# Fewer, larger gathers of old keys, and output stores and table loads moved within one DMA queue

## The diff under test

Two DMAs into `keys_old` gather three sequences each, one after the load of unit 4 and one after the load of unit 12, where before six of 768 KB stood after the loads of units 4, 7, 10, 13, 16 and 19. The load of the two bias tables and of window k1 moves from before the load of unit 38 (XFIRST + 2) to behind it. The stores of V, of the convolution state and of the copied state move from behind window n = 5 to between window n = 2 and window n = 3. Nothing that is computed changes.

```diff
--- before.py
+++ after.py
@@ -382,8 +382,6 @@
         return 3 if any(key_tile(*sample_slot(s + 3, pos)) >= 0 for pos in range(3)) else 4
     PIECES_AT = {u: 1 for u in (*range(NT, 3 * NT, 2), 11, 15, 19, 23, *range(3 * NT, XFIRST), XFIRST, XFIRST + 1)}
 
-    GATHER_AT = {SLOTS + 3 * b: b for b in range(AHEAD)}
-
     def pieces_until(u):
         return sum(n for v, n in PIECES_AT.items() if v < u)
 
@@ -506,19 +504,17 @@
             for a in range(OLD // P):
                 load(dst[:, a, :], rows.rearrange("(g r) n -> g r n", r=16)[a * 32:(a + 1) * 32, 0:4, :], name, (n, a))
 
-        def gather_old(b):
-
-            if b:
-                sp.wait_ge(*at("gathered", b - 1))
-            rows = A["cache_win_k"][0, b].rearrange("s h d -> s (h d)").rearrange("(g r) n -> g r n", r=16)
-            load(A["keys_old"][b].rearrange("(g r) n -> g r n", r=4), rows[0:OLD // 4, 0:4, :], "gathered", b)
+        def gather_old(b0, b1):
+
+            rows = A["cache_win_k"][0, b0:b1].rearrange("b (g r) h d -> b g r (h d)", r=16)
+            load(A["keys_old"][b0:b1].rearrange("b (g r) n -> b g r n", r=4), rows[:, 0:OLD // 4, 0:4, :], "gathered", b0)
 
         def turn_keys(p):
 
             b, k = divmod(p, AT)
             if p >= 2:
                 sp.wait_ge(*at(f"planes{p % 2}", (p - 2, 1, 1)))
-            if k == 0 and b == AHEAD - 1:
+            if k == 0 and b % 3 == 0:
                 sp.wait_ge(*at("gathered", b))
             t, name = HALVES[p % 2], f"turned{p % 2}"
             cols = slice(2 * P * k, 2 * P * (k + 1))
@@ -560,16 +556,11 @@
             weight(g + 1)
         p = 0
         for u in range(SLOTS, XFIRST + SLOTS - 1):
-            if u == XFIRST + 2:
-                assert p == PIECES + 2
-                for i in range(2):
-                    sp.wait_ge(*at(f"kept{i}", PIECES - 2 + i))
-                load(wt[:, :], A["prompt_bias"], "tables", "p")
-                load(ws[:, :], A["sample_bias"], "tables", "s")
-                window(1)
             weight(u)
-            if u in GATHER_AT:
-                gather_old(GATHER_AT[u])
+            if u == SLOTS:
+                gather_old(0, 3)
+            if u == NT + 4:
+                gather_old(3, 6)
             for _ in range(PIECES_AT.get(u, 0)):
                 key_stream(p)
                 p += 1
@@ -583,11 +574,27 @@
                 for i in range(2):
                     load(stage_u[:, i, :], A["state_conv"].rearrange("a b t c -> (a b t) c")[i * 120:(i + 1) * 120, :], "states", ("u", i))
 
+        for p in range(p, PIECES + 2):
+            key_stream(p)
+        for i in range(2):
+            sp.wait_ge(*at(f"kept{i}", PIECES - 2 + i))
+        load(wt[:, :], A["prompt_bias"], "tables", "p")
+        load(ws[:, :], A["sample_bias"], "tables", "s")
+        window(1)
         sp.wait_ge(*at("unit", LAST_IN))
         window(0)
         sp.wait_ge(*at("csq_used", 2 * CH - 1))
         sp.wait_ge(*at("cn", (CONV_ORDER[CH - 1], CT - 1)))
         window(2)
+        sp.wait_ge(*at("ztok", ("v", AT - 1, 2)))
+        for t in range(TT):
+            sp.dma_start(O["win_v_p"][0, 0, t * P:(t + 1) * P].rearrange("s h d -> s (h d)"), V[:, t, :]).then_inc(*mark("v_out", t, 16))
+        sp.dma_start(O["win_v_s"][0].rearrange("b t h d -> (b t) (h d)"), V[0:NS, TT, :]).then_inc(*mark("v_out", TT, 16))
+        sp.wait_ge(*at("cst", 1))
+        sp.dma_start(O["conv_p"][0, 0], cst[0][0:PAD, :]).then_inc(*mark("cst_out", "p", 16))
+        for b in range(BD):
+            sp.dma_start(O["conv_s"][0, b, PAD - TD:PAD, :], cst[1][b * TD:(b + 1) * TD, :]).then_inc(*mark("cst_out", b, 16))
+        sp.dma_start(O["conv_s"][0, :, 0:PAD - TD, :], A["state_conv"][0, :, TD:PAD, :]).then_inc(*mark("out", "cs", 16))
         for n in range(len(cached), 2 * BD):
             kind, b = ORDER_W[n - len(cached)]
             if kind == "k":
@@ -595,16 +602,6 @@
             else:
                 sp.wait_ge(*at("spv", b))
             window(n)
-            if n == 5:
-                sp.wait_ge(*at("ztok", ("v", AT - 1, 2)))
-                for t in range(TT):
-                    sp.dma_start(O["win_v_p"][0, 0, t * P:(t + 1) * P].rearrange("s h d -> s (h d)"), V[:, t, :]).then_inc(*mark("v_out", t, 16))
-                sp.dma_start(O["win_v_s"][0].rearrange("b t h d -> (b t) (h d)"), V[0:NS, TT, :]).then_inc(*mark("v_out", TT, 16))
-                sp.wait_ge(*at("cst", 1))
-                sp.dma_start(O["conv_p"][0, 0], cst[0][0:PAD, :]).then_inc(*mark("cst_out", "p", 16))
-                for i in range(BD):
-                    sp.dma_start(O["conv_s"][0, i, PAD - TD:PAD, :], cst[1][i * TD:(i + 1) * TD, :]).then_inc(*mark("cst_out", i, 16))
-                sp.dma_start(O["conv_s"][0, :, 0:PAD - TD, :], A["state_conv"][0, :, TD:PAD, :]).then_inc(*mark("out", "cs", 16))
         for e in range(2):
             sp.wait_ge(*at("ptr", (LAST_P2, parts_of(STEPS[LAST_P2][0]) - 1, e)))
         weight(XFIRST + SLOTS - 1)
```

## The program it belongs to

```python
DIL_CONFIGS = ((128, 1), (512, 4), (2048, 16))
KEYS_PER_BRANCH = 128

def dilated_branch_sample(q, kc, vc, dil):
    # q: (Bd,T,H,Dh); kc, vc: window buffer then new rows
    T = q.shape[1]
    wb = kc.shape[1] - T
    j = jnp.arange(KEYS_PER_BRANCH + 1)
    idx = wb + jnp.arange(T)[:, None] - dil * j[None, :]
    valid = idx >= 0
    idxc = jnp.maximum(idx, 0)
    kg = kc[:, idxc]
    vg = vc[:, idxc]
    s = jnp.einsum("bthd,btjhd->bthj", q, kg).astype(jnp.float32) * (HEAD_DIM ** -0.5)
    s = jnp.where(valid[None, :, None, :], s, -jnp.inf)
    m = jnp.max(s, axis=-1, keepdims=True)
    p = jnp.exp(s - m)
    den = jnp.sum(p, axis=-1, keepdims=True)
    o = jnp.einsum("bthj,btjhd->bthd", (p / den).astype(vc.dtype), vg)
    return o, (m + jnp.log(den))[..., 0]

def trunk_layer(x, is_prompt, win_k, win_v, conv_ctx, ffn_ctx, mem_k, mem_v, p):
    h = rms_norm(x, p["g_pre_mix"])
    q, k, v, a, gate = jnp.split(h @ p["w_in"], ...)
    # sample group: attention over the cached window and the new rows
    kc = jnp.concatenate([win_k, k], axis=1)
    vc = jnp.concatenate([win_v, v], axis=1)
    ...
    u_ctx = jnp.concatenate([conv_ctx, a * jax.nn.sigmoid(gate)], axis=1)
    new_conv = u_ctx[:, -(CONV_KERNEL - 1):]
    ...  # output projection, cross-attention, gated ConvFFN
    return x, k, v, new_conv, new_ffn
```

## Baseline

| what | us |
|---|---|
| median of 3 runs (lowest to highest) | 1746.06 (1744.73 to 1753.39) |
| the profiled execution, its own time | 1746.06 |
| its span in the trace | 1744.3 |
| TensorE (PE) busy | 1688.0 (97%) |
| VectorE (DVE) busy | 1112.6 (64%) |
| ScalarE (ACT) busy | 914.3 (52%) |
| 75 to 90 us: PE busy, share of the DMA engines busy | 15.00 of 15, 0.80 |
| 366 to 383 us: PE busy, DVE busy | 13.45 and 16.37 of 17 |
| 600 to 700 us: PE busy | 100.00 of 100 |

### One profiled run, no edit

How to read it: one execution, slowest core, us unless ns; L and a number is a source line. 1 busy time by engine, 2 the same in 40 slices (tenths; PEclk the granted TensorE clock), 3 DMA queues, 4 the chain that set the end, 5 groups by cost and what they waited for, 6 DMA issues and landing times.

```text
span 1744.3 us, 29781 instructions
## 1 busy us (share of the span) xinstructions
PE 1688.0 (97%) x11750; PEld 1576.6 (90%) x11750; DVE 1112.6 (64%) x2055; ACT 914.3 (52%) x1673; POOL 2.2 (0%) x12
## 2 busy tenths in 40 slices
PE   7999999989999999999998999999999999999998
PEld 7999999845669999888778999999999999999998
DVE  5489998777665776435457767644676534676533
ACT  7534434755666675545455555444545433555433
POOL 0000000000000000000000000000000000000000
PEclk9999999999999999999999999999999999999999
DMA  9899967495215645443533444444445444445443
GB/s 284 197 248 217 239 169 164 157 323 223 86 56 166 187 139 164 146 133 110 177 95 104 122 121 137 138 133 142 135 138 157 139 136 144 135 134 154 139 138 100
DMA packets 400672, 271.44 MB, mean 156 GB/s; under 512 B 54251, under 2 KB 374881, under 8 KB 399183
## 3 DMA queue, kind: packets, MB, share of 16 engines
q1 hardware_dynamic: 395688, 260.72, 51.9%
q10 hardware_dynamic: 4847, 8.83, 1.5%
HBM read 225.40 MB, written 27.23 MB: 145 GB/s over the span
## 4 chain that ended last, share of the span: by engine, by line
PE 79%; DVE 7%; ACT 5%; DMA 4%; issue 3%; SPq 1%; ACTq 1%; DVEq 0%
PE bank L1344 74%; PE bank L1341 5%; DMA raw<-in_w_in_dram 1%; ACT whi L702 1%; ACT WORDS L823 1%; DVE C L1957 1%; DMA raw<-in_w_mv_dram 1%; DVE wlo L1970 1%; ACT wide L716 1%; DVE cv L1957 1%; DVE Pp L1961 1%; DMA cached<-in_cache_win_v_dram 0%; DVE Y L1957 0%; DMA cached_t<-keys_turned 0%; DVE RSCF L2093 0%
## 5 line engine op out<-in xcount | busy, mean ns | idle before, releaser
L1344 PE MATMUL bank<-op_hi,whi 128*128 128x352 f32 x1632 | 538.8, 330 | 5.1 <-DVE wlo L1970 2.9
L1970 DVE TENSOR_TENSOR wlo<-raw,whi 128x1024 fp32r<-128x1024 f32 (+1 forms) x312 | 374.3, 1201 | 261.0 <-ACT whi L702 260.4
L1344 PE MATMUL bank<-op_hi,wlo 128*128 128x352 f32 x1632 | 524.6, 321 | 0.0
L1344 PE MATMUL bank<-op_lo,whi 128*128 128x352 f32 x1632 | 523.8, 321 | 0.0
L702 ACT ACTIVATE whi<-raw 128x1024 fp32r<-128x1024 f32 (+1 forms) x312 | 325.2, 1043 | 318.8 <-DMA raw<-in_w_down_dram 95.6
L1344 PEld LDWEIGHTS bank<-op_hi,whi 128*128 128x128 f32 x1632 | 306.9, 188 | 14.8 <-issue 10.1
L1344 PEld LDWEIGHTS bank<-op_lo,whi 128*128 128x128 f32 x1632 | 307.9, 189 | 0.6
L1344 PEld LDWEIGHTS bank<-op_hi,wlo 128*128 128x128 f32 x1632 | 306.6, 188 | 0.0
L1344 PE MATMUL bank<-fhi,whi 128*128 128x352 f32 x528 | 171.2, 324 | 0.0
L1344 PE MATMUL bank<-fhi,wlo 128*128 128x352 f32 x528 | 170.7, 323 | 0.0
L1344 PE MATMUL bank<-h1hi,whi 128*128 128x352 f32 x480 | 159.9, 333 | 3.4 <-DVE wlo L1970 3.4
(11 more groups left out here) (290 smaller groups left out, 2274.7 us busy)
## 6 DMA issues: line engine op xcount, KB each, us to landing
raw<-in_w_up_dram SPq DMA_DIRECT2D x132, 512.0 KB, 3.8
raw<-in_w_down_dram SPq DMA_DIRECT2D x48, 512.0 KB, 4.1
raw<-in_w_out_dram SPq DMA_DIRECT2D x24, 512.0 KB, 4.3
raw<-in_w_xq_dram SPq DMA_DIRECT2D x24, 512.0 KB, 4.2
raw<-in_w_xo_dram SPq DMA_DIRECT2D x24, 512.0 KB, 4.2
PLANES<-HALVES SPq DMA_DIRECT2D x96, 112.0 KB, 3.7
keys_turned<-WORDS SPq DMA_DIRECT2D x24, 448.0 KB, 3.2
cached_t<-keys_turned SPq DMA_DIRECT2D x6, 1792.0 KB, 9.5
```

What stands on the lines that cost most here:

```text
L1344: return pe.matmul(out, lhsT, rhs, start=first, stop=last, skip_group_check=shared)
L1970: dve.tensor_tensor(wlo[v % SLOTS][:, 0:nk, :], raw[v % SLOTS][:, 0:nk, :], whi[v % SLOTS][:, 0:nk, :].bitcast(F32), ALU.subtract).then_in ...
```

## On the chip

New time over old: 1.026, so slower.

| what | before | after |
|---|---|---|
| median, us | 1745.73 (1744.73 to 1753.39, 4 runs) | 1792.87 (1791.30 to 1793.66, 4 runs) |
| span of the profiled execution, us | 1744.3 | 1788.3 |
| TensorE busy, us | 1688.0 (97%) | 1693.5 (95%) |
| VectorE busy, us | 1112.6 | 1112.6 |

The change made the kernel 2.6% slower: the ratio is 1.026, with an interval of 1.0229 to 1.0289. The engines do the same work, and nearly all of the 44 us between the spans is time in which TensorE stands still or runs at its lower clock, before 160 us.

The account below looks back on a forecast made before the run. TensorE, busy 97% of the span, was taken as the bound, with time won or lost only where it idles ahead of the long stages behind the attention; -1.5 - 1 + 0.5 = -2 us gave 1744 us, range 1736 to 1752.

Parts of the forecast that it names:

- The added 1.5 MB behind units 4 and 12: Larger gathers behind these two weight loads, where weights are loaded well ahead of use: priced at nothing.
- Taking the gather behind unit 16 out of the chain: Ahead of the attention: removes a 1.44 us issue and slowed weight load; gain 1.5 us, bounded by 2.92 us idle.
- The tables and window k1 behind one more weight load: Bias tables and key window move behind a weight load issued within a microsecond or two of them: cost nothing.
- the stores ahead of window k3: Stores leave the place between windows of values; the last such window has less traffic ahead: gain 1 us.
- the delay of window k3: Key window issued some 3 us later in busy engines, landing around 371 us when TensorE needs it: cost 0.5 us.
- The values' windows: The last ends the chain, landing in 8.43 us; less traffic ahead gains 1 us, TensorE idling only 1.41 us there.
- The way to the other side: Late key window or key transposes hold up the weights' queue or TensorE: 8 us, 1755 us; slower by over 0.5%: 0.14.

## Afterwards

### Why the prediction was wrong

**The main cause.** The prediction was 1744 us, in a range of 1736 to 1752; the kernel took 1792.87, a ratio of 1.026. The cause is the order of dimensions in the two large gathers. With the 3 sequences outermost, a gather of 2304 KB ran on 3 of 16 DMA engines: while it ran alone the DMA share was 0.19, which is 3 of 16, and the rate 80 GB/s, and 2304 KB at 80 GB/s are 29.5 us. That agrees with the 29.3 us from the issue of the second gather (91.95 us) to when SyncE got free (121.20 us). With nothing altered but the order, the 96 groups outermost, the kernel took 1748.98 us against 1749.46 for the kernel before (ratio 0.9997, 0.9983 to 1.001). With three gathers of 2 sequences, the sequences outermost, the share was 0.13 at 54 GB/s, and the queue was held as long for two thirds of the bytes.

The Trainium skill, page "DMA: Bandwidth & Descriptors", section "Why a DMA increments its semaphore by 16 and not by 1", says that a DMA runs on the largest number of engines, up to 16, that divides the size of the slowest dimension (other than 1) on both sides. The traces agree with that rule: 3 sequences gave 0.19, 2 gave 0.13, and with the 96 groups outermost the share was 1.05 in the kernel before and 1.10 in the reordered one (20 to 35 us, other traffic included).

**How two transfers of 29 us became 44 us of kernel.** The weights stand in the same queue, and the one behind the first gather landed 34.23 us after its issue began. We read this as its share on the 3 slow engines waiting behind the gather; no view shows it engine by engine. SyncE itself was held too: 8.83 and 19.64 us for the issue of two DMAs behind the first gather, 28.32 us for one behind the second. TensorE lived on what was loaded already, and then stood: it idled 17.4 us from 35 to 60 us (0.5 before). The load of unit 12 was issued 20.2 us later than before, the cost of the first gather. At the second one TensorE worked until 122 us, but when the queue came free at 121.2 us, one more transpose, four copies and a store stood ahead of the next weight, which was issued at 127.94 and landed at 134.7 us. Then VectorE ran eight convolution steps of 1.3 us ahead of the low part of the weight, so TensorE's next full unit began at 151.07 us. From 120 to 151 us it idled 23.4 us (3.4 before), at a granted clock of 0.61 and 0.62 where it had been 1.00 and 0.88. By the window of k0 the kernel is 42.7 us late, of which 20.2 had arisen behind the first gather; the other 22.5 arose after it, where the second lies.

**Step by step.**

- The added 1.5 MB behind units 4 and 12 were to cost nothing, since the weights are loaded well ahead there. This step failed: it cost 41 us. It named no rate at which these bytes move, and no number of engines. Even 2304 KB at 320 GB/s, what the engines moved in all while the reordered gathers ran, are only 7 us, and those the weights did have in hand. At 80 GB/s they are 29.5 us, and they had not. The two large gathers alone, put into the kernel before, took 1790.55 us against 1749.46.
- Taking the gather behind unit 16 out of the chain was to gain 1.5 us. This is indicated, not shown. With tables and stores moved and the six gathers kept, the kernel took 1751.60 us; with the two reordered gathers in their place it took 1748.98, which is 2.6 us less, but the runs overlap (1747.66 to 1756.11 and 1743.18 to 1752.59). In the one trace of the latter TensorE began the attention's first product with old keys at 350.2 us, against 352.2 before.
- The tables and window k1 behind one more weight load were to cost nothing, and the stores ahead of window k3 to gain 1 us and cost 0.5. The two together, alone in the kernel before, gave a ratio of 1.0016 (1.0002 to 1.003), so 0.3 to 5 us lost. The sign was wrong, the size small. What was mis-sized is the delay of window k3: the prediction had it issued 3 us later, but the whole issue of the stores, 13.1 us here, stands ahead of it, and it was issued at 366.06 us, 10 us later than before, landed at 375.4, and TensorE waited for it up to 2.3 us. The values' windows left the chain, but that had cost TensorE only 0.8 us. In the trace with the reordered gathers window k3 is on the chain too (9.62 us from its issue at 361.83), and of the 2 us of lead 0.2 is left at 439 us.
- The way to the other side named a right place, the key transposes queued behind the second large gather that hold up the queue, but sized it as 8 us of traffic, and so stopped at 1755 us. A single transfer on 3 engines was not among the cases, and neither was a hold behind the first gather, where 20.2 us arose.

What stays open: why the issue of a DMA is held behind a gather on few engines, and how much of the 44 us is owed to the lower clock. Over the span, with the same 11750 matmuls, TensorE was idle 38.5 us more and busy 5.5 us more. How much of either the lower clock made was not measured; both follow from the same holds.

### What to carry to other kernels

Before merging several DMAs into one, look at what becomes the outermost dimension. The merged gathers that put a count of 2 or 3 in front ran on 2 or 3 engines here, and their cost was the bytes per engine at some 27 GB/s, not the bytes at the core's rate; the same DMA with a dimension of 96 in front lost nothing. What was issued behind such a transfer in the same queue came late as well, so watch for a DMA share that is a small multiple of 1/16 beside a long issue of the next DMA.

### What the runs showed of the hardware

One DMA engine moved about 27 GB/s in the DRAM-to-DRAM gather (80 GB/s on 3, 54 GB/s on 2). Behind a DMA on few engines, the issue of the next DMAs held SyncE for nearly the whole rest of the transfer (28.32 of 29.3 us); the trace has this time as issue. The granted clock fell to its lower level, 1.2 GHz (0.50 from 50 to 58 us), after TensorE had stood still since before 45 us, and it was still at 0.62 on average from 137 to 151 us, when TensorE was busy only 5.66 us of 14.
